# Attention A of a streaming encoder: maxima ahead of combinations, half products, transposes behind the next pair's scores, a chunked tail

## The chip, the core and the metric

The kernel runs on one core of one Trainium2 chip. A core has five engines with a queue of their own each: TensorE (PE) for matmuls, VectorE (DVE), ScalarE (ACT), GpSimd (POOL) and SyncE (SP, which here issues most DMAs). They meet only at semaphores: an instruction waits until a semaphore has reached a count, and one that has run raises a semaphore. An engine does its instructions in the order in which they were issued. The metric is the device time of one execution in microseconds; lower is better. PE's granted clock has two levels, 1.2 and 2.4 GHz; the profile gives its mean as a fraction of full speed.

## The reference, cut to what matters

One inference step of a two-layer encoder, for 1024 new frames of one request and 64 frames of another that has 256 cached ones. The first layer mixes with differential attention (A) and a causal pooling (B) side by side, the second with sliding-window attention (C); a gated convolution network follows each. The change lies in A and in the output projection behind it:

```python
def diff_core(q, k, v, lam, mask):
    s = jnp.einsum('bqhmd,bkhmd->bhmqk', q, k).astype(jnp.float32) * (A_DH ** -0.5)
    if mask is not None:
        s = jnp.where(mask, s, -jnp.inf)
    p = jax.nn.softmax(s, axis=-1)
    a = p[:, :, 0] - lam * p[:, :, 1]
    return jnp.einsum('bhqk,bkhe->bqhe', a.astype(v.dtype), v)
...
    a = (rmsnorm(a, subln) * (1.0 - lam_init)).reshape(B, S, A_WIDTH)
    p, new_pool = pool_mix(u, pool_hist, n_hist, pool_w, pool_scale)
    out = jnp.concatenate([a, p], axis=-1) @ w_out
```

A head (of four) has two sets of queries and keys, m = 0 and 1; a softmax is taken of each, and the weighted difference of both multiplies the values. A query sees the keys of its own 64-frame chunk and of all before it.

## The kernel before

Activations lie transposed, features on the partitions and the 1088 frames (1024 and 64) along the free axis, cut into chunks of 364, 364 and 360 columns (`CHUNKS`) and into nine row tiles of 128 frames, the last of 64 (`ROWS`). A product of float32 accuracy is made of three: high part times high part, high times low, low times high. So a matrix tile of 128 x 128 takes 9 matmuls over the three chunks (`products`).

**Pairs.** Attention A runs over 36 pairs of a row tile t and a head h (`PAIRS`), in the order of tiles 7, 6, 5, 4, then 8 (the 64 sample frames), then 3, 2, 1, 0. A pair of tile t has 128(t + 1) keys, one of tile 8 has 320. So p = 0 to 15 have 1024 to 640 keys, p = 16 to 19 have 320, and p = 20 to 35 have 512 down to 128. The steps of a pair, each on its engine:

- `scores(p)`, PE: scores of m = 0 and m = 1 into the banks 0 to 3 of PSUM, with a mask product at the end. Over 512 keys each m fills two banks (`two_banks`), and the next pair must wait for both exponentials of this one; at 512 and fewer, p takes banks by turns, and the scores may run one pair ahead.
- `maxes(p, [0, 1])`, DVE: the negative row maxima `nm` of both m, straight from PSUM.
- `exps(p)`, ACT: the exponentials `E` and their row sums.
- `combine(p)`, DVE: the reciprocal of the sums, a factor `cc`, and `comb`, the weighted difference.
- `probs(p)`, PE: the transposes of `comb` by blocks of 128 keys into banks 4 and 5; `probs_out(p)`, ACT: copies of them into `AT`.
- `values(p)`, PE: products with the values into bank 6; `head_out(p)`, ACT: scaled copy to `oN` and the sum of its squares.

The order of each queue is written out by hand in a loop over p. On PE, step p is `scores(p)`, a product of the pooling part if one is due, `values(p-2)`, `probs(p-1)`. On DVE it is `combine(p-1)`, `maxes(p)`, the add of such a product, splits of weights. On ACT it is `head_out(p-3)`, `exps(p)`, `probs_out(p-1)`, high parts of weights.

**Products beside the pairs.** The pooling half of the output projection needs no attention. Its 24 products (`PQ`: 8 column tiles u times 3 chunks c) of 12 matmuls each are put between the pairs: `pq_fill(j)` on PE into bank 7, `pq_add(j)` on DVE to the residual. There is only bank 7, so a product waits for the add of the one before (`pq_ev`). `PQ_AT` places 15 of them at p = 2 to 16 and four at p = 18, 20, 22 and 24; five (from `PQ_TAIL` on) are left for the tail. The weights come by two buffers; a high part is made on ACT (`pq_hi`), a low part on DVE (`pq_lo`), two tiles ahead.

**Tail.** After the last pair ACT takes the root of the mean squares, DVE the reciprocal; DVE normalises row tiles 0, 3 and 6 of `oN`, POOL the other six. For each tile t PE transposes the four heads into bank 4 or 5 by turns (t + 2 waits for `so_lo` of t), ACT makes the high part `so_hi`, DVE the low part `so_lo`. Behind the transposes of tiles 0 to 4 stands one of the five products that are left. Only when all nine tiles are done does unit 0 of the output projection begin: 36 matmuls over the attention half of the first column tile, then unit 1, and so on.

Of the kernel before, what the change touches and what calls it, by code (L numbers as in the profile page):

```python
# [25 lines left out]
ACT = mybir.ActivationFunctionType  # L26
AX_X = mybir.AxisListType.X

P = 128
D = 1024  # L30
KT = D // P
HK = KT // 2
# [14 lines left out]
RT = 9  # L47
ROWS = [P] * 8 + [DEC]
CHUNKS = [(0, 364), (364, 364), (728, 360)]
# [9 lines left out]
def build(nc, io):  # L59
    ctx = ExitStack()  # L60
    with ctx:
# [28 lines left out]
        xn0, xn1 = region_x("0", R0), region_x("1", R1)  # L90
# [69 lines left out]
        def small(name, shape, dt=F32):  # L160
            nonlocal o
            size = int(np.prod(shape[1:])) * (2 if dt == BF16 else 4)
            t = at(name, o, shape, dt)
            o += (size + 31) // 32 * 32
            return t
# [13 lines left out]
        maskL = small("maskL", [P, P], BF16)  # L179
        maskR = small("maskR", [P, 2, 256], BF16)  # L180
        epsT = small("epsT", [P, 1])
        ss = small("ss", [P, RT])
        std = small("std", [P, RT])
        rs = small("rs", [P, RT])
# [24 lines left out]
        PS = ctx.enter_context(nc.psum_tensor("PS", [P, 8, 512], F32))  # L209
# [24 lines left out]
        def S(name):  # L234

            if name not in made:
                made[name] = ctx.enter_context(nc.semaphore(name))
            return made[name]
# [101 lines left out]
        def two_banks(p):  # L340

            return KEYS[PAIRS[p][0]] > 512
# [6 lines left out]


        PQ = 3 * KT
        PQ_AT = {p: j for j, p in enumerate(list(range(2, 17)) + [18, 20, 22, 24])}
        PQ_TAIL = len(PQ_AT)

        def pq_products(j):
            u, c = j // 3, j % 3
            a, width = CHUNKS[c]
            for n in range(HK):
                x = [xn0[i][:, HK + n, a:a + width] for i in range(2)]
                for m, (w, y) in enumerate(((pqhi, x[0]), (pqhi, x[1]), (pqlo, x[0]))):  # L360
                    last = nc.tensor.matmul(PS[:, 7, 0:width], w[:, u % 2, n, :], y,  # L361
                                            start=(n == 0 and m == 0), stop=(n == HK - 1 and m == 2))
            return last
# [363 lines left out]
        def _(act):  # L727
# [125 lines left out]
            def op_first_hi(l, s):  # L853

                reached(act, l, f"op_raw{s}", 16)
                if l == 0:
                    act.wait_ge(S("st_u"), 32)
                nc.scalar.copy(whi_op[l][:, s], OUTP[l]["raw"][:, s]).then_inc(S("op_hi"), 1)

            def pq_hi(u):  # L860
                act.wait_ge(S(f"pq_raw{u % 2}"), 16 * (u // 2 + 1))
                if u >= 2:
                    act.wait_ge(S("pq_mm"), 3 * (u - 1))
                nc.scalar.copy(pqhi[:, u % 2], pqraw[:, u % 2]).then_inc(S("pq_hi"), 1)
# [44 lines left out]
            for p in range(NP_ + 3):  # L909
                if p >= 3:  # L910
                    head_out(p - 3)
                if p < NP_:
                    exps(p)
                if 1 <= p <= NP_:
                    probs_out(p - 1)
                if p < 2:
                    pq_hi(p)
                j = PQ_AT.get(p)
                if j is not None and j % 3 == 2 and j // 3 + 2 < KT:
                    pq_hi(j // 3 + 2)  # L920
                if p in (SAMPLE_DONE + 8, SAMPLE_DONE + 10):
                    op_first_hi(0, p // (SAMPLE_DONE + 10))
            act.wait_ge(S("at_ss"), NP_)
            nc.scalar.activation(rso[:, :, :], sso[:, :, :], ACT.Sqrt, scale=1.0 / P,
                                 bias=epsT[:, 0:1]).then_inc(S("so_sqrt"), 1)
# [302 lines left out]
        def _(dve):  # L1228
# [112 lines left out]
            def pq_lo(u):  # L1341
                dve.wait_ge(S("pq_hi"), u + 1)
                split_lo(pqlo[:, u % 2], pqraw[:, u % 2], pqhi[:, u % 2]).then_inc(S("pq_lo"), 1)

            def pq_add(j):
                a, width = CHUNKS[j % 3]
                dve.wait_ge(S("pq_mm"), j + 1)
                if j == 0:
                    dve.wait_ge(S("h_pool"), 5)
                h = H[:, j // 3, a:a + width]  # L1350
                tt(h, PS[:, 7, 0:width], h, ALU.add).then_inc(S("pq_ev"), 1)
# [29 lines left out]

            dve.wait_ge(S("lam"), 4)
            for p in range(NP_ + 1):
                if p >= 1:
                    combine(p - 1)
                if p < NP_:
                    maxes(p, [0, 1])
                if 1 <= p <= 2:
                    pq_lo(p - 1)
                if p in PQ_AT:  # L1390
                    pq_add(PQ_AT[p])
                j = PQ_AT.get(p - 1)
                if j is not None and j % 3 == 2 and j // 3 + 2 < KT:
                    pq_lo(j // 3 + 2)
                if p in (SAMPLE_DONE + 9, SAMPLE_DONE + 11):
                    op_first_lo(0, p // (SAMPLE_DONE + 11))

            dve.wait_ge(S("so_sqrt"), 1)
            nc.vector.reciprocal(rso[:, :, :], rso[:, :, :]).then_inc(S("so_rec"), 1)
            dve.wait_ge(S("so_rec"), 1)  # L1400
            tail = PQ_TAIL
            for t in range(RT + 1):
                if t < RT and t % 3 == 0:
                    nr = ROWS[t]
                    tt(oN[0:nr, t], oN[0:nr, t], rso[0:nr, t, :].unsqueeze(2).to_broadcast([nr, A_H, P]), ALU.mult) \
                        .then_inc(S("so_n"), 1)
                if t >= 1:
                    nr, cols = ROWS[t - 1], slice(P * (t - 1), P * (t - 1) + ROWS[t - 1])
                    dve.wait_ge(S("so_hi"), t)
                    split_lo(xn0[1][:, 0:4, cols], PS[:, 4 + (t - 1) % 2, :].rearrange("p (h r) -> p h r", h=4)[:, :, 0:nr],  # L1410
                             xn0[0][:, 0:4, cols], subg[:, 0:1]).then_inc(S("so_lo"), 1)
                if tail < PQ:
                    pq_add(tail)
                    tail += 1

            def add_residual(s, k):
                for (src, dst) in pieces(s, H[:, bass.ds(k, 1), :].rearrange("p k r -> p (k r)")):
# [372 lines left out]
        def _(pe):  # L1790
# [170 lines left out]
                                            start=b == 0, stop=b == n - 1)  # L1961
                last.then_inc(S("at_pv"), 1)

            def pq_fill(j):

                if j % 3 == 0:
                    pe.wait_ge(S("pq_lo"), j // 3 + 1)
                if j:
                    pe.wait_ge(S("pq_ev"), j)
                pq_products(j).then_inc(S("pq_mm"), 1)  # L1970

            pe.wait_ge(S("c_set"), C_ALL)
            for p in range(NP_ + 2):
                if p < NP_:
                    scores(p)
                if p in PQ_AT:
                    pq_fill(PQ_AT[p])
                if p >= 2:
                    if p == 2:
                        pe.wait_ge(S("ue_ev"), 1)  # L1980
                        pe.wait_ge(S("vc_in"), 16)
                    values(p - 2)
                if 1 <= p <= NP_:
                    if p == 1:
                        pe.wait_ge(S("kc_ev"), 3)
                    probs(p - 1)
            for t in range(RT):
                nr = ROWS[t]
                if t % 3:
                    pe.wait_ge(S("so_n_pool"), t - t // 3)  # L1990
                else:
                    pe.wait_ge(S("so_n"), t // 3 + 1)
                if t >= 2:
                    pe.wait_ge(S("so_lo"), t - 1)
                for h in range(A_H):
                    last = nc.tensor.transpose(PS[:, 4 + t % 2, h * P:h * P + nr], oN[0:nr, t, h, :], ident[0:nr, 0:nr])
                last.then_inc(S("so_tr"), 1)

                if PQ_TAIL + t < PQ:
                    pq_fill(PQ_TAIL + t)  # L2000
            pe.wait_ge(S("so_lo"), RT)

            def out_projection(o):
                t, l, x, nk = o["tag"], o["l"], o["x"], len(o["ks"])
                c0 = 8 * (o["n"] - 1)

                def unit(u, s, hi, lo, free):
                    reached(pe, l, f"{t}_lo", u + 1)
                    if free is not None:
                        pe.wait_ge(S("fin_h"), free)  # L2010
                    for n, k in enumerate(o["ks"]):
                        last = products(s, n, nk, hi[:, s, k, :], lo[:, s, k, :], x[0][:, k, :], x[1][:, k, :])
                        if n == HK - 1 and nk == KT:
                            last.then_inc(S(f"{t}_mid"), 1)
                    last.then_inc(S(f"{t}_mm"), 1)

                for s in range(2):
                    unit(s, s, whi_op[l], wlo_op[l], None)
                with pe.Fori(1, 4) as j:
                    for s in range(2):  # L2020
                        unit(2 * j + s, s, whi, wlo, c0 + 2 * j + s - 1)
# [344 lines left out]
```

## Time and profile before

| | us |
|---|---|
| median of 3 runs | 2504.02 (2503.84 to 2504.59) |
| the profiled execution | 2507.74 |
| its span, first to last instruction | 2506.0 |
| PE busy in the span | 2432.9 (97%) |
| DVE busy | 1407.8 (56%) |
| ACT busy | 811.9 (32%) |
| mean granted clock of PE | 0.979 |

Times within the span are in microseconds from its start. A busy time is the union of an engine's instructions; matmuls are pipelined and their ends are modelled, so two that follow each other overlap in the rows, and the distance of their starts is what one costs. PE's shares over a whole program hide that its stages have different limits: the pairs run from 253.65 on, the second unit of the output projection begins at 449.76.

### The profile page before, as it was taken

What the parts mean: (1) busy time and instruction counts of PE and PEld (TensorE: products, weight loads), DVE (VectorE), ACT (ScalarE), POOL (GpSimd) and SP (SyncE); (2) the same over time, 40 slices, a digit from 0 to 9 for tenths busy, and PEclk for the clock granted to TensorE, in tenths of its full rate; (3) what the DMA queues carried; (4) which work ended last, traced back from release to release, by engine and by line L of the source; (5) the groups of instructions that cost most, each with busy time, mean ns of one, the idle gap of its engine ahead of it and who ended that gap; (6) DMA issues with size and microseconds to landing.
All of it is one profiled execution on the core that took longest, in us unless ns stands there. A gap on an engine that the chain in (4) does not pass through costs nothing.

```text
span 2506.0 us, 36338 instructions
## 1 busy us (share of the span) xinstructions
PE 2432.9 (97%) x14953; PEld 2364.1 (94%) x14953; DVE 1407.8 (56%) x1993; ACT 811.9 (32%) x1402; POOL 161.6 (6%) x107
## 2 busy tenths in 40 slices
PE   8998897999999999999999899999999999999998
PEld 7997675999999999999999788899999999999998
DVE  4445665655555555555565577345555565555557
ACT  5323665332212222222145467223121222212224
POOL 3434001000000000000040000000000000000003
PEclk9999998999999999999999999899999999999999
DMA  5112100211110110111011100111111111111101
GB/s 152 52 52 72 35 10 9 68 51 51 50 50 33 39 45 33 50 50 50 18 37 45 28 1 2 34 59 59 51 50 50 33 34 50 33 50 50 50 1 73
DMA packets 107872, 110.44 MB, mean 44 GB/s; under 512 B 3160, under 2 KB 97791, under 8 KB 107788
## 3 DMA queue, kind: packets, MB, share of 16 engines
q1 hardware_dynamic: 102852, 106.81, 13.5%
q10 hardware_dynamic: 4936, 2.47, 0.4%
q8 instruction: 58, 0.95, 0.2%
q14 instruction: 26, 0.21, 0.0%
HBM read 99.92 MB, written 9.42 MB: 44 GB/s over the span
## 4 chain that ended last, share of the span: by engine, by line
PE 81%; DVE 2%; ACT 1%; issue 0%; ACTq 0%; DVEq 0%
PE PS L228 72%; PE PS L2287 3%; PE PS L2242 1%; PE PS L2270 1%; PE PS L2090 1%; PE PS L2141 1%; PE PS L361 0%; PE PS L2300 0%; PE PS L264 0%; PE PS L2102 0%; PE PS L290 0%; ACT zs_o L729 0%; DVE resid L1774 0%; DVE resid L1757 0%; ACT E L1160 0%
## 5 line engine op out<-in xcount | busy, mean ns | idle before, releaser
L228 PE MATMUL PS<-xhi,uphi_f 128*128 128x364 f32 x2064 | 456.9, 330 | 0.5 <-issue 0.5
L228 PE MATMUL PS<-xhi,uplo_f 128*128 128x364 f32 x2064 | 455.9, 329 | 0.0
L228 PE MATMUL PS<-xlo,uphi_f 128*128 128x364 f32 x2064 | 455.6, 329 | 0.0
L228 PEld LDWEIGHTS PS<-xhi,uphi_f 128*128 128x128 f32 x2064 | 358.4, 188 | 1.7 <-issue 0.7
L228 PEld LDWEIGHTS PS<-xhi,uplo_f 128*128 128x128 f32 x2064 | 358.6, 188 | 0.0
L228 PEld LDWEIGHTS PS<-xlo,uphi_f 128*128 128x128 f32 x2064 | 358.4, 188 | 0.0
L1561 DVE TENSOR_TENSOR resid<-PS,resid 128x728 f32<-128x728 f32 x320 | 216.7, 719 | 181.7 <-PE PS L228 181.7
L228 PE MATMUL PS<-hhi_f,dhi_f 128*128 128x364 f32 (+1 forms) x1008 | 222.8, 329 | 2.2 <-DVE hlo_f L1234 2.2
L228 PE MATMUL PS<-hlo_f,dhi_f 128*128 128x364 f32 (+1 forms) x1008 | 222.9, 330 | 0.0
L228 PE MATMUL PS<-hhi_f,dlo_f 128*128 128x364 f32 (+1 forms) x1008 | 222.9, 330 | 0.0
L1002 ACT COPY edge<-ext_f 128x4 f32 (+1 forms) x86 | 17.1, 199 | 531.9 <-DVE ext_f L1487 531.9
L228 PE MATMUL PS<-xhi,whi 128*128 128x364 f32 (+1 forms) x816 | 183.0, 333 | 0.4 <-DVE wlo L1234 0.4
L228 PE MATMUL PS<-xhi,wlo 128*128 128x364 f32 (+1 forms) x816 | 180.5, 330 | 0.0
L228 PE MATMUL PS<-xlo,whi 128*128 128x364 f32 (+1 forms) x816 | 180.3, 329 | 0.0
L1495 DVE SCALAR_TENSOR_TENSOR c_f<-ext_f,par,c_f 128x1090 f32<-128x1090 f32 x86 | 116.3, 1353 | 109.9 <-ACT c_f L729 109.9
L228 PEld LDWEIGHTS PS<-hhi_f,dhi_f 128*128 128x128 f32 x1008 | 175.2, 188 | 2.5 <-DVE hlo_f L1234 2.5
L228 PEld LDWEIGHTS PS<-hhi_f,dlo_f 128*128 128x128 f32 x1008 | 175.5, 188 | 0.0
L228 PEld LDWEIGHTS PS<-hlo_f,dhi_f 128*128 128x128 f32 x1008 | 175.2, 188 | 0.0
L1482 DVE COPY ext_f<-par 128x2 f32 (+1 forms) x86 | 14.5, 169 | 242.6 <-PE PS L228 242.6
L228 PEld LDWEIGHTS PS<-xhi,whi 128*128 128x128 f32 x816 | 141.4, 189 | 2.3 <-DVE wlo L1234 1.0
L228 PEld LDWEIGHTS PS<-xhi,wlo 128*128 128x128 f32 x816 | 141.9, 188 | 0.0
L228 PEld LDWEIGHTS PS<-xlo,whi 128*128 128x128 f32 x816 | 141.9, 188 | 0.0
(292 smaller groups left out, 3247.9 us busy)
## 6 DMA issues: line engine op xcount, KB each, us to landing
graw<-in_w_up SPq DMA_DIRECT2D x22, 1024.0 KB, 5.0
vraw<-in_w_up SPq DMA_DIRECT2D x22, 1024.0 KB, 5.0
draw<-in_w_down SPq DMA_DIRECT2D x22, 1024.0 KB, 5.0
wraw<-in_w_in_even SPq DMA_DIRECT2D x16, 512.0 KB, 3.9
wraw<-in_w_in_odd SPq DMA_DIRECT2D x10, 512.0 KB, 4.3
wraw<-in_w_out_odd SPq DMA_DIRECT2D x8, 512.0 KB, 4.1
out_y_prompt<-yN SPq DMA_DIRECT2D x8, 512.0 KB, 2.8
xnat<-in_x_prompt SPq DMA_DIRECT2D x3, 1024.0 KB, 6.3
```

What stands on the lines that cost most here:

```text
L228: last = nc.tensor.matmul(PS[:, 3 * s + c, 0:width], w, x[:, a:a + width], start=(k == 0 and n == 0), stop=(k == nk - 1 and n == 2))
L1002: nc.scalar.copy(edge[:, :, :, bass.ds(col, 1)], b.ext[:, s, 960:EXT].rearrange("p (a c) -> p a c", c=66)[:, :, 64:66].unsqueeze(3))
L1482: nc.vector.tensor_copy(e[:, 2 + SEQ:4 + SEQ].unsqueeze(2), par[:, 3 * l + 2, :].rearrange("p (i t) -> p i t", i=2)[:, :, bass.ds(T + FT * ...
L1495: nc.vector.scalar_tensor_tensor(out=c, in0=e[:, 1:EXT - 1], scalar=par[:, 3 * l, bass.ds(col + 44, 1)], in1=c, op0=ALU.mult, op1=ALU.add) ...
L1561: last = tt(dst, src, dst, ALU.add)
L2090: last = nc.tensor.matmul(PS[:, y_bank(c, k), 0:w], wt[:, n, col], h[:, n, a:a + w], start=(n == 0 and m == 0), stop=(n == 1 and m == 2))
L2141: last = nc.tensor.matmul(PS[:, 3 + c, 0:width], w[:, 1, k, :], y, start=(k == 0 and n == 0), stop=(k == KT - 1 and n == 2))
L2242: last = nc.tensor.matmul(PS[0:nq, 2 * v + par_, jj * 256 + c0:jj * 256 + c1], q2T[half, 2 * b + jj, rows_of(t)], keys, start=jj == 0, sto ...
L2270: last = nc.tensor.transpose(PS[0:bs, 4 + kt, i * P:i * P + nq], E2[0:nq, v, i, kt * P:kt * P + bs], ident[0:nq, 0:nq])
L2287: last = nc.tensor.matmul(PS[0:nq, 6, i * C_DH:(i + 1) * C_DH], PT2[0:bs, v, kt, i, 0:nq], vals, start=kt == kts[0], stop=kt == 1)
```

## The change

- DVE: where neither p nor p - 1 has over 512 keys (p from 17 to 35), `maxes(p)` comes ahead of `combine(p-1)`. The other pairs keep the order.
- PE: in each step `probs(p-1)` comes directly behind `scores(p)`, then the products, then `values(p-2)`.
- Products are cut into halves of 6 matmuls (`pq_half`), placed by `PQ_STEPS`: two halves at p = 2, 4, ..., 16, one at p = 3, 5, ..., 15 and at each p from 17 to 35. That makes 42 halves, 21 products; three are left for the tail. The half that begins a product waits for the add of the one before, and DVE adds in the step of the second half. `PQ_FREES` moves the preparing of weights along.
- Tail: products 21 and 22 come ahead of the transposes, product 23 behind those of tile 2. Unit 0 of the output projection is cut by chunks (`first_tile(c)`): chunk 0 behind the transposes of tile 5, chunk 1 behind those of tile 8, chunk 2 then, each as soon as its row tiles are done.
- ACT: a root of a constant (`root`) after step 36, ahead of the last two head outputs, so that the table of the root is loaded there.

```diff
+        root = small("root", [P, 1])
...
-        PQ_AT = {p: j for j, p in enumerate(list(range(2, 17)) + [18, 20, 22, 24])}
-        PQ_TAIL = len(PQ_AT)
-
-        def pq_products(j):
+        PQ_TAIL = PQ - 3
+        PQ_STEPS = sorted(list(range(2, len(PAIRS))) + list(range(2, 18, 2)))
+        PQ_AT = {p: [i for i, at_p in enumerate(PQ_STEPS) if at_p == p] for p in PQ_STEPS}
+        PQ_FREES = {PQ_STEPS[6 * u + 5]: u + 2 for u in range(KT - 2)}
+
+        def pq_products(j, ns):
...
-            for n in range(HK):
+            for n in ns:
...
+                if p == NP_:
+                    nc.scalar.activation(root[:, :], epsT[:, :], ACT.Sqrt)
...
             for p in range(NP_ + 1):
+                early = p < NP_ and not two_banks(p) and not two_banks(p - 1)
+                if early:
+                    maxes(p, [0, 1])
                 if p >= 1:
                     combine(p - 1)
-                if p < NP_:
+                if p < NP_ and not early:
                     maxes(p, [0, 1])
                 if 1 <= p <= 2:
                     pq_lo(p - 1)
-                if p in PQ_AT:
-                    pq_add(PQ_AT[p])
...
+                for q in PQ_AT.get(p, ()):
+                    if q % 2:
+                        pq_add(q // 2)
...
+            pq_add(PQ_TAIL)
             dve.wait_ge(S("so_sqrt"), 1)
...
-                if tail < PQ:
-                    pq_add(tail)
-                    tail += 1
+                if t in (0, 4):
+                    pq_add(PQ_TAIL + 1 + t // 4)
...
+            def pq_half(j, half):
+
+                if half == 0:
+                    if j % 3 == 0:
+                        pe.wait_ge(S("pq_lo"), j // 3 + 1)
+                    if j:
+                        pe.wait_ge(S("pq_ev"), j)
+                last = pq_products(j, (2 * half, 2 * half + 1))
+                if half:
+                    last.then_inc(S("pq_mm"), 1)
+
+            def first_tile(c):
+
+                if c == 0:
+                    pe.wait_ge(S("op_lo"), 1)
+                pe.wait_ge(S("so_lo"), 3 * c + 3)
+                a, width = CHUNKS[c]
+                hi, lo = whi_op[0], wlo_op[0]
+                for n, k in enumerate(OUTP[0]["ks"]):
+                    x = [xn0[i][:, k, a:a + width] for i in range(2)]
+                    for m, (w, y) in enumerate(((hi, x[0]), (hi, x[1]), (lo, x[0]))):
+                        last = nc.tensor.matmul(PS[:, c, 0:width], w[:, 0, k, :], y,
+                                                start=(n == 0 and m == 0), stop=(n == HK - 1 and m == 2))
+                if c == 2:
+                    last.then_inc(S("op_mm"), 1)
...
                 if p < NP_:
                     scores(p)
-                if p in PQ_AT:
-                    pq_fill(PQ_AT[p])
+                if 1 <= p <= NP_:
+                    if p == 1:
+                        pe.wait_ge(S("kc_ev"), 3)
+                    probs(p - 1)
+                for q in PQ_AT.get(p, ()):
+                    pq_half(q // 2, q % 2)
                 if p >= 2:
...
                     values(p - 2)
-                if 1 <= p <= NP_:
-                    if p == 1:
-                        pe.wait_ge(S("kc_ev"), 3)
-                    probs(p - 1)
+            for j in (PQ_TAIL, PQ_TAIL + 1):
+                for half in range(2):
+                    pq_half(j, half)
...
-                if PQ_TAIL + t < PQ:
-                    pq_fill(PQ_TAIL + t)
-            pe.wait_ge(S("so_lo"), RT)
+                if t == 2:
+                    for half in range(2):
+                        pq_half(PQ_TAIL + 2, half)
+                if t in (5, 8):
+                    first_tile(t // 3 - 1)
+            first_tile(2)
...
                 for s in range(2):
+                    if l == 0 and s == 0:
+                        continue
                     unit(s, s, whi_op[l], wlo_op[l], None)
```

## Rows read from the trace of the kernel before

**Rows 1.** Table of stretches: length, busy time and instructions by engine, granted clock.

```profile
267.09:350.74 83.65, 83.65 (x588) 69.96 (x588) 58.76 (x92) 51.23 (x128) 0.00 (x0) 1.00 0.07 20
350.74:415.38 64.64, 55.53 (x354) 40.17 (x353) 41.46 (x110) 47.70 (x178) 0.00 (x0) 0.89 0.03 9
415.38:449.76 34.38, 25.27 (x133) 23.34 (x133) 10.85 (x18) 8.86 (x15) 7.42 (x7) 0.80 0.00 0
```

**Rows 2.** Timeline (start, us, what) of the large pair p = 3.

```profile
273.88 1.99 PE L1926 MATMUL PS<-kT,qT 64*128 64x512 f32 x8
...
279.35 0.20 ACT L874 ACTIVATION_READ_ACCUMULATOR E<-PS,nm 128x1 f32 x1
...
279.65 0.17 DVE L1371 RECIPROCAL rsum<-sums 128x2 f32<-128x2 f32 x1 [0.92 <-ACT E L874]
...
280.16 1.28 DVE L1378 SCALAR_TENSOR_TENSOR comb<-E,cc 128x1024 f32<-128x1024 f32 x1
...
280.68 1.77 PE L1926 MATMUL PS<-kT,qT 64*128 64x512 f32 x8
```

**Rows 3.** Timeline, scores of two following small pairs (384, then 256 keys).

```profile
388.76 0.92 PE L1926 MATMUL PS<-kT,qT 64*128 64x384 f32 x4
...
391.77 0.70 PE L1926 MATMUL PS<-kT,qT 64*128 64x256 f32 x4
```

**Rows 4.** Timeline of PE in small pairs, 512 and 256 keys, first product matmul included.

```profile
372.89 0.43 PE L361 MATMUL PS<-xhi,pqhi 128*128 128x360 f32 x1
...
374.96 1.05 PE L1960 MATMUL PS<-vN,AT 128*128 128x128 f32 x8
...
375.85 0.60 PE L1944 MATMUL PS<-ident,comb 128*128 128x128 f32 x4
...
376.38 1.13 PE L1926 MATMUL PS<-kT,qT 64*128 64x512 f32 x4
...
398.81 0.68 PE L1960 MATMUL PS<-vN,AT 128*128 128x128 f32 x4 [0.22 <-ACT oN L729]
...
399.33 0.38 PE L1944 MATMUL PS<-ident,comb 128*128 128x128 f32 x2
...
399.64 0.70 PE L1926 MATMUL PS<-kT,qT 64*128 64x256 f32 x4
```

**Rows 5.** DVE by line and shape, 350 to 416: busy, mean ns | idle.

```profile
L1359 DVE TENSOR_REDUCE nm<-PS 128x1 f32<-128x512 f32 x8 | 5.1, 683 | 0.6 <-PE PS L1929 0.5
...
L1378 DVE SCALAR_TENSOR_TENSOR comb<-E,cc 128x512 f32<-128x512 f32 x4 | 3.0, 752 | 0.1
...
L1359 DVE TENSOR_REDUCE nm<-PS 128x1 f32<-128x128 f32 x8 | 1.9, 284 | 0.4 <-PE PS L1929 0.4
...
L1378 DVE SCALAR_TENSOR_TENSOR comb<-E,cc 128x128 f32<-128x128 f32 x4 | 1.4, 352 | 0.1
```

**Rows 6.** Timeline of DVE in p = 4: maxima, then the add.

```profile
282.51 2.09 DVE L1359 TENSOR_REDUCE nm<-PS 128x1 f32<-128x896 f32 x2 [1.07 <-PE PS L1929]
...
284.71 0.53 DVE L1351 TENSOR_TENSOR resid<-PS,resid 128x360 f32<-128x360 f32 x1
```

**Rows 7.** Timeline of the tail.

```profile
416.22 1.28 ACT L924 ACT_TABLE_LOAD   x1
...
419.03 1.11 PE L1996 MATMUL PS<-ident,oN 128*128 128x128 f32 x4 [3.67 <-DVE oN L1405]
...
430.06 0.74 DVE L1235 SCALAR_TENSOR_TENSOR xlo<-PS,subg,xhi 128x512 fp32r<-128x512 f32 x1
...
449.76 0.66 PE L228 MATMUL PS<-xhi,whi_op 128*128 128x364 f32 x3
```

**Rows 8.** Table of stretches again, before and after the clock falls.

```profile
392.00:402.00 10.00, 5.98 (x48) 4.28 (x47) 6.77 (x21) 8.85 (x34) 0.00 (x0) 0.99 0.10 28
402.00:412.00 10.00, 9.50 (x47) 6.67 (x47) 5.99 (x22) 7.87 (x36) 0.00 (x0) 0.50 0.09 27
```

**Rows 9.** Timeline of PE, scores of p = 1.

```profile
259.51 3.78 PE L1926 MATMUL PS<-kT,qT 64*128 64x512 f32 x8 [3.84 <-ACT E L874]
```

More of the change, by code:

```diff
@@ L917, in _ @@
                     pq_hi(p)
-                j = PQ_AT.get(p)
-                if j is not None and j % 3 == 2 and j // 3 + 2 < KT:
-                    pq_hi(j // 3 + 2)
+                if p in PQ_FREES:
+                    pq_hi(PQ_FREES[p])
                 if p in (SAMPLE_DONE + 8, SAMPLE_DONE + 10):
                     op_first_hi(0, p // (SAMPLE_DONE + 10))
+                if p == NP_:
+                    nc.scalar.activation(root[:, :], epsT[:, :], ACT.Sqrt)
             act.wait_ge(S("at_ss"), NP_)
@@ L1389, in _ @@
                     pq_lo(p - 1)
-                if p in PQ_AT:
-                    pq_add(PQ_AT[p])
-                j = PQ_AT.get(p - 1)
-                if j is not None and j % 3 == 2 and j // 3 + 2 < KT:
-                    pq_lo(j // 3 + 2)
+                for q in PQ_AT.get(p, ()):
+                    if q % 2:
+                        pq_add(q // 2)
+                if p - 1 in PQ_FREES:
+                    pq_lo(PQ_FREES[p - 1])
                 if p in (SAMPLE_DONE + 9, SAMPLE_DONE + 11):
                     op_first_lo(0, p // (SAMPLE_DONE + 11))
+            pq_add(PQ_TAIL)
             dve.wait_ge(S("so_sqrt"), 1)
@@ L1400, in _ @@
             dve.wait_ge(S("so_rec"), 1)
-            tail = PQ_TAIL
             for t in range(RT + 1):
@@ L1962, in values @@
                 last.then_inc(S("at_pv"), 1)
[L1964 to L1970, printed above, removed]
+            def pq_half(j, half):
[20 more added lines that the diff above has]
+                    last.then_inc(S("op_mm"), 1)
             pe.wait_ge(S("c_set"), C_ALL)
```

## The prediction

> **What bounds the kernel now.** I read the table of stretches first, over the part of the program that the diff touches: the 14 pairs of 1024 to 640 keys (p = 2 to 15), the 20 pairs of 512 keys and fewer with the last two steps, and the tail up to the second unit of the output projection [rows 1]. Outside these 182.67 us the code is the same. In the first stretch TensorE (PE) is busy for all of its 83.65 us, VectorE (DVE) and ScalarE (ACT) are not: PE's work is the bound, and a product taken out there is worth its length. In the second PE has 55.53 of 64.64 us, and only at a mean clock of 0.89. In the third it stands idle for 9.11 of 34.38 us.
>
> Next the timeline of a large pair, p = 3 [rows 2]. From its scores to those of p = 4 pass 6.80 us. The chain that the next scores must wait for (scores, maxima, both exponentials; a pair of this size fills all four score banks) ends at 279.55, so 5.67 us after the pair's start and 1.1 us before PE is ready. That is how much PE work can leave such a pair before the exponentials take over.
>
> Then a small pair. Before the change `combine(p-1)` comes ahead of `maxes(p)` on DVE, and PE has `values(p-2)`, in some pairs a product too, between `scores(p)` and `probs(p-1)`. So the probabilities of p-1 never depend on the scores of p, and PE's work lies beside the chain of maxima, exponentials and combination that sets the pace (about 3 us for a pair of 384 keys without a product: 388.76 to 391.77 [rows 3]).
>
> **The change part by part.** *The new cycle in the small pairs.* For p of 17 and over DVE now does `maxes(p)` ahead of `combine(p-1)`, and the maxima wait for `scores(p)`. PE does `probs(p-1)` directly behind `scores(p)`, and these transposes wait for `combine(p-1)`. Both are queues in order. So between the last score and the first transpose PE waits for both maxima and the whole combination, every time; the half product and `values(p-2)`, which could cover that, stand behind the waiting transposes. A period is a plain sum: scores + (maxima + combination) + transposes + half product + values.
>
> PE's part [rows 4]: for 512 keys values 0.89 (374.96 to 375.85), transposes 0.53, scores about 1.19 with mask and handover: 2.61 us. For 256 keys 0.52, 0.31 and 0.74: 1.57. By the number of keys this makes 2.09 for 384, 1.05 for 128, 1.83 for the sample's 320. The five sum to 9.15; four heads each, 36.6 us. A product takes 2.07 us (372.89 to 374.96), a half with its switch 1.05: 20 halves, 21.0. Together 57.6.
>
> The wait [rows 2, 5]: two maxima of 683 ns, 0.51 us from the reciprocal's start to that of the combining instruction (279.65 to 280.16), 752 ns for the latter, 0.05 handover, less 0.15 where neighbours overlap: 2.53 us at 512 keys. At 128 keys (284 and 352 ns) it is 1.33. Between them 2.13, 1.93 and 1.73 for 384, 320 and 256. Sum 9.65, times four heads 38.6 us, 1.93 a pair.
>
> To 57.6 + 38.6 come 2.6 at the front (p = 16 has the old order on DVE and two halves with an add between, and the values and transposes of the 640-key pairs run into the first steps) and 4.6 for the last two steps: last add and combination 1.4, transposes and copy 0.5, table load and dummy root 1.5, head and last values 1.2. The stretch becomes 103.4 us, 38.7 more than 64.64. The exponentials, which now can start while PE waits, and the head outputs lie under this period: ACT's chain needs less than 3 us a pair.
>
> *Products moved.* In p = 2 to 15 there were 14 products; now 21 halves run there. The seven odd pairs lose a half each, 7 times 1.04 = 7.2 us, and p = 3 comes out at 5.8, just what its chain allows. But in p = 4, 8 and 12 one product ends and the next begins, both in bank 7: the second half must wait for the add, which DVE does only behind this pair's maxima. For p = 4 the scores start at 280.68 and the maxima end at 284.60 [rows 6]; the add's 0.53 makes it about 285.2, while PE would be ready at 284.4: 0.8 lost, and less with fewer keys, 2.0 for the three. Net gain 5.2. Transposing earlier costs nothing here: the combination of p-1 (at p = 3 it ends at 281.44, 1.9 us after the exponentials [rows 2]) is ready about when the scores of p do.
>
> *The tail.* Before, PE ends the last values at 415.38, waits 3.67 us behind the transposes for normalised rows and only then finds its first product, and the output projection's unit 0 waits for all nine tiles; unit 1 starts at 449.76 [rows 1, 7]. After, two products fill the first wait, and unit 0 is cut into three chunks, two of them between transposes. PE's work at full clock: three products 6.2, nine groups of transposes 4.6, unit 0's 36 matmuls 6.2, together 17.0. What stays are the wait for the add between products 21 and 22 (0.6) and about three waits of 1.0 while ACT copies a tile and DVE takes 0.74 us to split it [rows 7], with two banks in turn: 20.6 us after the last values. Gain 13.8, of which I take 13.6. The dummy root gains nothing: its 1.28 us of table load [rows 7] move ahead of the last head output in the same serial chain (already in the 4.6); without its cover this would cost the same again. The two products that leave the tail are in this sum; of the 19 products that ran beside the pairs there are now 21, half of them in the small pairs, and those are in theirs. SP's loads of product weights hang on the same semaphores, two column tiles ahead, and are needed no sooner. POOL normalises its six tiles after the same reciprocal, ahead of which DVE now has the add of product 21; PE does product 22 meanwhile.
>
> *The clock.* Sum at full clock: -5.2 + 38.7 - 13.6 = +19.9 us. PE now stops for 1.3 to 2.5 us in each small pair. Before, PE was busy for 5.98 of the 10 us at whose end the granted clock fell from 2.4 to 1.2 GHz, and it stayed low over the next ten with 9.50 us busy [rows 8]; and behind a single wait of 3.84 us the scores took 3.78 instead of 1.99 us [rows 2, 9]. After, it has 57.6 of some 96 us to do. At the low level all the way the small pairs' PE work would cost 0.9 times 57.6, 52 us more; at the full level nothing. The rows are on both sides: the ten microseconds ahead of the fall were nearly all at full clock, and the tail, which begins at the low level and has five whole products, comes to a mean of 0.80 [rows 1], while the half products are new in most small pairs. I take a quarter, 13 us. Total +33.
>
> The Trainium skill (TensorE: Matmul & The Clock Gate, A second HAM failure mode: psum-queue depth-cycling) describes TensorE idling briefly and often between groups of matmuls, so that its clock swings between both levels. By that the sum would lie above +20 and below +72, as I have it. The fall in that stretch of short waits [rows 8] agrees; how often the clock would come back no row here shows.
>
> **The rivals.** *The clock collapses.* The small pairs run at 1.2 GHz nearly throughout: +72, some 2576 us. For it speaks the stretch that stayed low for ten microseconds [rows 8]; against it that the low level itself makes PE's work longer beside waits that stay, with half a product in every pair.
>
> *PE does not stand.* If the half product and the values ran while the transposes wait, the 38.6 of waits would vanish, and PE's work alone would set the pace: 64.8 instead of 64.64 in the middle, -18.6 in all, 2485 us. It decides the sign from a wait of 0.93 us a pair downwards (18.6 over 20 pairs). Against it: at 419.03 PE had been idle for 3.67 us behind transposes while a product whose operands were ready stood next in its queue [rows 7]. The Trainium skill (TensorE: Matmul & The Clock Gate, Part 2: What happens when you issue a matmul) says that matmuls keep their order and only weight loads are pulled ahead; the row agrees.
>
> *The waits are halved.* If the first maximum ran well under the second half's scores, or DVE's queue moved faster than these means, so that a pair waits 1 us, all the rest as summed, the result is within 0.2% of no change.
>
> *Milder.* Full clock, and the front, the last steps and the tail each some us kinder than summed: +5 to +15, about 2514 us.
>
> **How the numbers follow.** Forecast, period as a serial sum, with a clock between the levels: 0.74. Collapse 0.09, PE not standing 0.07, halved waits 0.04, milder 0.06. The profiled execution took 2507.74 us (span 2506.0), so the sum makes 2540.7; the median of the runs lies 3.7 lower, at 2504.02: 2537. The forecast's own range is 2519 (no clock loss, terms 5 kinder) to 2553 (half of PE's work at the low level, terms 5 worse). Widened towards the milder case and the lower part of the collapse: 2515 to 2562. A measurement of this kernel tells some 0.2%, 5 us, from no change. Faster 0.07, same 0.04, slower 0.89.
>
> **What would show it.** Right: in the changed profile PE's longest waits name DVE's combination as releaser, 1.3 to 2.5 us each, some 20 of them ahead of the transposes; the 384-key pairs take 5.3 us or more; DVE's maxima wait for PE in every small pair; odd large pairs take about 1 us less, p = 4, 8 and 12 about 0.8 more; the last values and the second projection unit lie some 21 us apart. Wrong: small pairs of 3 to 3.5 us, PE's matmuls of a half product starting ahead of the transposes, or no low clock at all with the total at +20. The steps most likely to be off are the clock's 13 us and the tail's three waits.

## The result and the profile after

| | before | after |
|---|---|---|
| median, us | 2504.26 (2503.84 to 2504.59, 4 runs) | 2546.35 (2544.63 to 2547.57, 4 runs) |
| the profiled execution | 2507.74 | 2546.44 |
| its span | 2506.0 | 2544.6 |
| mean granted clock | 0.979 | 0.978 |

The changed kernel is slower: 1.0168 times the time of before, 95% interval 1.0153 to 1.0184, 42.1 us by the medians and 38.6 by the two profiled spans (the profile of before lies 3.5 us above its median).

In the changed kernel the lines are shifted: scores stand in L1932, the mask product in L1935, maxima in L1363, the combination in L1382, transposes in L1950, values in L1966, products in L364, the chunks of unit 0 in L1991, the transposes of the tail in L2023. The table of stretches of the changed kernel has the same columns as [rows 1]: from and to, length, then busy time and instructions of PE, PE's weight loads, DVE, ACT and POOL, then the granted clock and the DMA's share and rate. Its first four rows are the stretches of [rows 1], with p = 2 apart from p = 3 to 15; then come the six stretches of the small pairs (p = 16; 320 keys; 512; 384; 256; 128 and the end); then six single microseconds in the sample's pairs.

```profile
265.70:275.32 9.62, 9.62 (x47) 7.17 (x47) 6.25 (x10) 4.60 (x9) 0.00 (x0) 0.69 0.18 55
275.32:348.07 72.75, 70.52 (x500) 57.68 (x500) 48.99 (x77) 45.67 (x119) 0.00 (x0) 1.00 0.04 12
348.07:471.87 123.80, 82.26 (x421) 65.17 (x421) 45.44 (x118) 52.80 (x181) 0.00 (x0) 0.81 0.02 7
471.87:492.72 20.85, 16.56 (x109) 15.50 (x108) 9.81 (x16) 7.25 (x14) 7.93 (x7) 1.00 0.00 1
...
348.07:353.99 5.92, 4.81 (x32) 3.84 (x32) 2.47 (x5) 2.76 (x11) 0.00 (x0) 1.00 0.01 3
353.99:373.85 19.86, 14.09 (x62) 10.22 (x61) 6.95 (x18) 7.38 (x28) 0.00 (x0) 0.75 0.05 13
373.85:404.63 30.78, 20.82 (x93) 14.76 (x92) 10.38 (x22) 11.59 (x34) 0.00 (x0) 0.72 0.00 1
404.63:432.43 27.80, 19.09 (x90) 16.43 (x90) 9.75 (x23) 10.02 (x32) 0.00 (x0) 0.75 0.00 1
432.43:453.35 20.92, 13.80 (x78) 11.79 (x78) 8.54 (x24) 10.40 (x35) 0.00 (x0) 0.84 0.04 13
453.35:471.87 18.52, 9.63 (x72) 8.12 (x72) 7.35 (x27) 10.65 (x41) 0.00 (x0) 1.00 0.05 15
...
355.00:356.00 1.00, 0.00 (x0) 0.00 (x0) 0.96 (x4) 0.64 (x3) 0.00 (x0) 1.00 0.00 0
356.00:357.00 1.00, 0.34 (x4) 0.25 (x4) 0.57 (x2) 0.48 (x2) 0.00 (x0) 1.00 0.00 0
357.00:358.00 1.00, 1.00 (x4) 1.00 (x4) 0.00 (x0) 0.37 (x2) 0.00 (x0) 0.50 0.00 0
358.00:359.00 1.00, 1.00 (x5) 1.00 (x5) 0.00 (x0) 0.00 (x0) 0.00 (x0) 0.50 0.00 0
359.00:360.00 1.00, 1.00 (x6) 1.00 (x5) 0.53 (x1) 0.62 (x1) 0.00 (x0) 0.50 0.00 0
...
361.00:362.00 1.00, 0.62 (x4) 0.06 (x2) 0.35 (x1) 0.74 (x3) 0.00 (x0) 1.00 0.00 0
```

Against [rows 1]: the small pairs take 123.80 us instead of 64.64, the tail 20.85 instead of 34.38. The large pairs from p = 3 on take 72.75; before they took 76.86 (273.88 to 350.74). With 2.8 more in p = 2 (9.62 against 6.79, at a clock of 0.69 in a profile where it happened to be low there), and 1.4 and 4.4 less in the unchanged code ahead of p = 2 and behind the tail, this is the whole difference: -1.4 + 2.8 - 4.1 + 59.2 - 13.5 - 4.4 = +38.6. The three stages that the change means to alter make +41.6 of it. The rest changes from one profile to the next: from unit 1 to the end, where all kernels have the same instructions, the twelve profiles of this document lie between 2051.7 and 2056.3 us, and p = 2 took 6.8, 8.2 to 8.4 or 9.6 us.

The waits of PE from 250 to 520 us: who waited for whom, us in total, times, longest.

```profile
PE PS L1950 <- DVE comb L1382: 38.9, 21, 2.5
...
PE PS L364 <- DVE resid L1355: 3.1, 5, 0.6
...
PE PS L1966 <- ACT oN L732: 2.0, 1, 2.0
```

The first row is the new cycle, called the ring below: the transposes on PE wait for the combination, which stands behind the maxima on DVE, which wait for the scores, which stand ahead of the transposes on PE. The timeline shows it: two sample pairs and a pair of 128 keys.

```profile
356.67 0.39 PE L1950 MATMUL PS<-ident,comb 64*128 64x64 f32 x3 [1.92 <-DVE comb L1382]
356.99 0.67 PE L364 MATMUL PS<-xhi,pqhi 128*128 128x360 f32 x1
357.45 0.50 PE L364 MATMUL PS<-xlo,pqhi 128*128 128x360 f32 x1
357.75 0.50 PE L364 MATMUL PS<-xhi,pqlo 128*128 128x360 f32 x1
...
363.54 0.39 PE L1950 MATMUL PS<-ident,comb 64*128 64x64 f32 x3 [1.92 <-DVE comb L1382]
...
460.88 0.49 PE L1932 MATMUL PS<-kT,qT 64*128 64x128 f32 x4
...
461.43 0.49 DVE L1363 TENSOR_REDUCE nm<-PS 128x1 f32<-128x128 f32 x2 [0.35 <-PE PS L1935]
...
462.34 0.35 DVE L1382 SCALAR_TENSOR_TENSOR comb<-E,cc 128x128 f32<-128x128 f32 x1
462.75 0.33 PE L1950 MATMUL PS<-ident,comb 128*128 128x128 f32 x1 [1.34 <-DVE comb L1382]
...
463.92 0.38 PE L1966 MATMUL PS<-vN,AT 128*128 128x128 f32 x2
464.23 0.49 PE L1932 MATMUL PS<-kT,qT 64*128 64x128 f32 x4
...
471.41 0.46 PE L1966 MATMUL PS<-vN,AT 128*128 128x128 f32 x2 [2.04 <-ACT oN L732]
```

Scores, maxima of these scores, combination of the pair before, its transposes, half product, values, next scores: nothing of it overlaps, and the pair takes 464.23 - 460.88 = 3.35 us. The single microseconds show what comes on top: in the wait the granted clock is 1.00 while PE does nothing; as the work begins it falls to 0.50, and the products start 0.30 us apart (357.45, 357.75) instead of some 0.17 at full clock. By the time the clock is up again, PE is at the end of its work and waits once more. So it goes behind twelve of the fifteen waits from p = 17 to 31; behind the three that end at 402.14, 441.20 and 451.54, and in the 128-key pairs, the clock stays at 1.00, and in one wait (392 to 394) it stays at 0.50.

### The profile page after: what moved, and what is told of

Same layout as the page of the kernel before. It is cut to its first block, busy times and chain, and to the rows that moved or that the text cites. A ratio compares the mean times of both kernels' runs of the same rounds, so it can differ in the third digit from the quotient of the medians.

```text
span 2544.6 us, 36339 instructions
## 1 busy us (share of the span) xinstructions
PE 2441.7 (96%) x14953; PEld 2369.6 (93%) x14953; DVE 1406.9 (55%) x1993; ACT 814.1 (32%) x1403; POOL 161.8 (6%) x107
## 4 chain that ended last, share of the span: by engine, by line
PE 91%; DVE 4%; ACT 2%; issue 1%; POOL 1%; DMA 0%; ACTq 0%; POOLq 0%; DVEq 0%
PE PS L229 76%; PE PS L2319 2%; PE PS L364 2%; PE PS L1932 2%; PE PS L1966 1%; PE PS L2274 1%; PE PS L2302 1%; PE PS L1950 1%; PE PS L2122 1%; DVE nm L1363 1%; PE PS L2173 1%; DVE comb L1382 1%; ACT zs_e L806 1%; PE PS L1863 0%; PE PS L2332 0%
```

## The experiments

Theory A: the ring of both new orders, and the clock's answer to its waits, costs the time. Theory B: the half products in the small pairs do. Theory C: PE's new order does so alone. "The stretch" below runs from the scores of p = 16 to the start of the last values (123.34 us in the changed kernel at a clock of 0.81), "the tail" from there to unit 1 (21.31 at 1.00).

**1. Combinations first again, all else as changed.**

```diff
-                early = p < NP_ and not two_banks(p) and not two_banks(p - 1)
+                early = False
```

> Only DVE's order goes back: the combination of p-1 ahead of the maxima of p in every pair; PE's order, the half products and the tail stay as changed. Theory A (the loss is the ring: transposes behind the scores on PE and maxima ahead of the combination on DVE, with a low clock that these waits bring): the ring is open, a small pair takes the larger of PE's work (3.2 us at 384 keys) and the chain of maxima, exponentials and combination (3.0); the 20 pairs and their end take about 66 instead of 123.8 us, the whole 2485 to 2497 us. Theory B (the half products in the small pairs are the loss, whatever the order): no more than 10 us better than the change, over 2535. Theory C (PE's order alone is the loss, since the transposes stand ahead of the work that could cover them): over 2530, with waits of some 2 us for the combination still there.

Measured 2492.82 us (2491.13 to 2493.79), 0.9953 [0.9936, 0.9970] of before. The stretch takes 69.01 us at a clock of 1.00. PE's waits for the combination are down to 4.8 us in 7. Time and waits are as A had them (2485 to 2497 us). B falls: the half products are all still there.

```profile
PE PS L1950 <- DVE comb L1382: 4.8, 7, 1.2
```

**2. and 3. PE's old order alone, and both old orders** (this edit together with that of 1). The transposes go behind the values again:

```diff
                 if p < NP_:
                     scores(p)
-                if 1 <= p <= NP_:
...
-                    probs(p - 1)
                 for q in PQ_AT.get(p, ()):
                     pq_half(q // 2, q % 2)
...
                     values(p - 2)
+                if 1 <= p <= NP_:
...
+                    probs(p - 1)
```

> Only PE's order goes back: scores of p, halves, values of p-2, transposes of p-1; DVE still does the maxima ahead of the combination. Theory A: half product and values cover most of the wait (1.8 of 2.1 us at 384 keys, 1.9 of 2.5 at 512), a 384-key pair takes 3.5 us, the 20 pairs about 70 us; with some 3 us more lost where a product is split, 2490 to 2502 us. Theory B: over 2535. Theory C: as fast as with both orders old, some 2490.

> Both orders go back; half products and the chunked tail stay. Theory A: within 8 us of the run with DVE's order alone put back, since either order alone opens the ring: 2484 to 2500 us, faster than the kernel before by the tail's 13 us less what the splits cost. Theory B: over 2535, no better than the change.

Measured 2495.77 us (2494.77 to 2498.07), 0.9965 [0.9953, 0.9978], and 2493.74 us (2492.12 to 2494.46), 0.9957 [0.9941, 0.9974]. Both lie where A had them. The four kernels make a square:

| | PE old order | PE new order |
|---|---|---|
| DVE combination first | 2493.74, stretch 65.35 | 2492.82, stretch 69.01 |
| DVE maxima first | 2495.77, stretch 70.06 | 2546.35, stretch 123.34 |

The stretches of the four, by column from the top:

```profile
348.64:413.99 65.35, 61.34 (x418) 47.35 (x418) 46.10 (x119) 49.72 (x180) 0.00 (x0) 0.99 0.05 13
348.07:418.13 70.06, 63.79 (x419) 47.80 (x418) 44.63 (x119) 49.71 (x180) 0.00 (x0) 0.99 0.04 13
...
347.91:416.92 69.01, 61.09 (x418) 47.34 (x418) 45.95 (x118) 49.60 (x180) 0.00 (x0) 1.00 0.04 13
348.07:471.41 123.34, 81.80 (x418) 64.71 (x418) 45.44 (x118) 52.51 (x180) 0.00 (x0) 0.81 0.02 7
```

PE's order alone adds 3.7 us to the stretch, DVE's alone 4.7, both together 58.0. (What PE's order alone costs there it gives back elsewhere: from p = 3 to p = 16 it takes 72.78 us instead of 74.18, and its tail 22.77 at a clock of 0.93 instead of 25.05 at 0.82.) So C falls too: neither is at fault by itself. Only with both does a transpose of p - 1 wait for something that waits for the scores of p.

**4. and 5. The wait filled.** To tell the waits' length from what the clock makes of them, PE gets work that it can do in the wait. The products go to a score bank whose exponentials are done, and nobody reads them.

```diff
+                if p < NP_ and not two_banks(p) and not two_banks(p - 1):
+                    for m in range(2):
+                        pe.wait_ge(S(f"at_exp{m}"), p)
+                    for _ in range({512: 4, 384: 3, 320: 3, 256: 2, 128: 2}[KEYS[PAIRS[p][0]]]):
+                        nc.tensor.matmul(PS[:, (p + 1) % 2, 0:512], ident[:, :], kT[:, 0, 0:512], start=True, stop=True)
                 if 1 <= p <= NP_:
```

> The change with 2 to 4 more float32 matmuls of 128 x 128 by 128 x 512 between the scores of p and the transposes of p-1 in the pairs from 17 on, into a score bank that has been read; nothing reads what they write. They are shorter than the wait that stands there. Theory A: the waits for the combination end where they ended, but the granted clock stays at 2.4 GHz, and the 20 pairs come down from 123.8 us to about 104: 2522 to 2532 us although PE does more. If the clock loss is not due to the waits: the same or slower than the change, 2546 or more.

Measured 2538.35 us (2535.33 to 2539.23), 1.0134 [1.0117, 1.0151]: faster, but short of the 2522 to 2532 that were expected. The clock is at 1.00 in the stretch, which takes 112.15 us. Three extra products took 2.84 us where 1.92 had been waited, so the sets were longer than the waits that they fill:

```profile
353.58 2.84 PE L2004 MATMUL PS<-kT,ident 128*128 128x512 f32 x6
```

The second of the two has one or two fewer in every pair (2, 2, 2, 1 and 1 by the same keys).

> The change with fewer extra matmuls behind the scores of the pairs from 17 on: two of 128 x 512 (0.9 us each, as the run before showed) at 512, 384 and 320 keys, one at 256 and 128, so that each set ends inside the wait. Nothing reads what they write. Theory A (clock loss from the waits): with the clock at 2.4 GHz all the way the 20 pairs and their end take 102 to 105 us instead of 123.8, the whole 2522 to 2530 us; where so few matmuls don't hold the clock, up to 2540. If the waits were not behind the clock loss: 2545 or more.

Measured 2527.84 us (2525.52 to 2528.82), 1.0093 [1.0078, 1.0109]: inside the 2522 to 2530 that were expected. PE does more, and the program is 18.5 us faster than the changed kernel. Timeline and table of stretches of this kernel:

```profile
355.25 0.39 PE L1950 MATMUL PS<-ident,comb 64*128 64x64 f32 x3
355.57 0.43 PE L364 MATMUL PS<-xhi,pqhi 128*128 128x360 f32 x1
355.84 0.33 PE L364 MATMUL PS<-xlo,pqhi 128*128 128x360 f32 x1
356.01 0.33 PE L364 MATMUL PS<-xhi,pqlo 128*128 128x360 f32 x1
```

```profile
346.65:450.03 103.38, 91.34 (x479) 57.18 (x478) 45.46 (x118) 52.54 (x180) 0.00 (x0) 1.00 0.03 8
```

The same matmuls at the same place in the ring start 0.17 us apart. The stretch is 103.38 us at a clock of 1.00, 19.96 less than 123.34: that is the clock's part. The rest of the ring is still there: 103.38 against 65.35. The program gains a little less than the stretch, since this kernel's tail has a clock of 0.86 and takes 24.07 us instead of 21.31.

**6. The old tail** on the kernel with both old orders: products 21 to 23 behind the transposes of tiles 0 to 2, unit 0 whole, no early root; the halves stay.

```diff
-            pq_add(PQ_TAIL)
...
-                if t in (0, 4):
-                    pq_add(PQ_TAIL + 1 + t // 4)
+                if PQ_TAIL + t < PQ:
+                    pq_add(PQ_TAIL + t)
...
-            for j in (PQ_TAIL, PQ_TAIL + 1):
-                for half in range(2):
-                    pq_half(j, half)
...
-                if t in (5, 8):
-                    first_tile(t // 3 - 1)
-            first_tile(2)
+            pe.wait_ge(S("so_lo"), RT)
```

> Both orders old and the tail old as well (the three products behind the transposes of tiles 0 to 2, unit 0 whole behind all nine tiles, no early root); only the half products in their new places stay. If the chunked tail is worth what its stretch shows (20.9 against 34.4 us, of which 4.5 are the two products that left): 9 us more than with both orders old and the new tail, 2500 to 2506 us, that is about the time of the kernel before. If the projection behind the tail had hidden it anyway: 2494, as with the new tail.

Measured 2499.95 us (2498.16 to 2502.11), 0.9984 [0.9975, 0.9993]: the new tail is worth 6.2 us by medians, less than the 9 that were expected. Here is the tail of this kernel, then that of kernel 3:

```profile
412.13:444.07 31.94, 23.42 (x110) 20.79 (x111) 10.06 (x16) 9.14 (x17) 7.42 (x7) 0.73 0.00 1
...
413.99:439.04 25.05, 20.76 (x111) 19.47 (x111) 9.96 (x16) 7.54 (x16) 7.42 (x7) 0.82 0.00 1
```

Behind the same pairs the new one is 6.9 us shorter. Ahead of it the early root makes the last values of kernel 3 wait 2.27 us instead of 0.77, so that 5.4 of the 6.9 are left in these profiles. Both tails are slowed by the clock. So of the 13.5 us between before and after about half is put down to the tail's order; the rest, two products fewer and the clock (1.00 throughout the tail of the changed kernel), was not taken apart by a run.

**7. No split product in an even pair** (on the kernel of 1: two halves at p = 2, 5, ..., 23, so that both belong to the same product, one at the others).

```diff
-        PQ_STEPS = sorted(list(range(2, len(PAIRS))) + list(range(2, 18, 2)))
+        PQ_STEPS = sorted(list(range(2, len(PAIRS))) + list(range(2, 24, 3)))
```

> As the run with DVE's order alone put back, but the pairs with two halves are p = 2, 5, 8, ..., 23, so that no pair ends one product and begins the next. Splits cost (about 1 us each at p = 4, 8, 12 and 16 in the changed kernel): 2487 to 2491 us, against 2492.8. If the halves that move to the small pairs cost there what the splits gave: within 1 us of it.

Measured 2490.13 us (2488.36 to 2493.06), 0.9944 [0.9930, 0.9955], 2.7 below kernel 1, as expected. From p = 3 to p = 16 it takes 67.82 us instead of 72.78; two halves fewer there are 2.1 of these 4.96 (at 1.04 each), which leaves 2.9 for the waits of the three splits. The two halves lengthen the stretch by 1.25, to 70.26.

**8. No early root** (on the kernel of 1).

```diff
-                if p == NP_:
-                    nc.scalar.activation(root[:, :], epsT[:, :], ACT.Sqrt)
```

> As the run with DVE's order alone put back, without the early root of a constant. If moving the table load gains nothing, since the same serial chain carries it: within 1.5 us of 2492.8, and the time from the copy of the last transposes to the root of the mean squares the same within 0.3 us. If it takes 1.28 us out of the chain: that time, and the whole, 1.3 us longer.

Measured 2488.56 us (2488.27 to 2489.81), 0.9941 [0.9928, 0.9955]: 4.3 faster than kernel 1, and both expectations missed it. The timeline of kernel 1, then of kernel 8:

```profile
414.32 0.33 PE L1950 MATMUL PS<-ident,comb 128*128 128x128 f32 x1 [1.17 <-DVE comb L1382]
...
415.03 1.28 ACT L926 ACT_TABLE_LOAD   x1
416.32 0.20 ACT L926 ACTIVATE root<-epsT 128x1 f32<-128x1 f32 x1
416.43 0.35 ACT L732 ACTIVATE oN<-PS,rsum 128x128 f32<-128x128 f32 x1
...
416.92 0.77 PE L1966 MATMUL PS<-vN,AT 128*128 128x128 f32 x2 [2.04 <-ACT oN L732]
...
417.79 0.51 PE L364 MATMUL PS<-xlo,pqhi 128*128 128x364 f32 x1
418.10 0.51 PE L364 MATMUL PS<-xhi,pqlo 128*128 128x364 f32 x1
```

```profile
412.29 0.33 PE L1948 MATMUL PS<-ident,comb 128*128 128x128 f32 x1 [1.18 <-DVE comb L1380]
...
413.39 0.46 PE L1964 MATMUL PS<-vN,AT 128*128 128x128 f32 x2 [0.55 <-ACT oN L732]
...
413.86 0.32 PE L364 MATMUL PS<-xlo,pqhi 128*128 128x364 f32 x1
414.02 0.33 PE L364 MATMUL PS<-xhi,pqlo 128*128 128x364 f32 x1
...
414.71 1.28 ACT L926 ACT_TABLE_LOAD   x1
```

With the root, the load stands ahead of a head output that frees the bank of the last values: PE waits 2.04 us instead of 0.55, and behind the longer wait the clock is at the low level (products 0.31 us apart, 417.79 and 418.10, instead of 0.16). Without it the load runs while PE has two products. From the last transposes to unit 1 pass 25.37 us with the root (414.32 to 439.69) and 22.41 without (412.29 to 434.70): 2.96, half of it the wait, half the clock. Of the 5.2 us between these two profiles another 1.46 lie in p = 2 (8.22 us against 6.76), where both have the same instructions; so the 4.3 by medians are more than the load is seen to cost.

**9. Neither splits nor root** (7 and 8 together), and **10. the changed kernel without the root alone**, with the edits shown.

> The kernel with combinations first on DVE, doubles of halves shifted to p = 2, 5, ..., 23 as in the run without splits, and no early root. If the two savings are separate, it is the run without the root (2488.6 us) less what removing the splits gave (2.4 us by medians): 2486, between 2484.5 and 2488. Rival: the 4.3 us without the root were a chance of where the clock fell, and then it comes out at 2489 to 2491, no better than the run without splits.

> The changed kernel with all of its orders, only the early root left out. Theory: the table load of 1.28 us ahead of the last head output costs what PE waits longer for it (2.04 us instead of some 0.55, as in the pair of kernels with the old DVE order), 1.5 us, and beyond that only what the clock does behind the wait. In the changed kernel's profile the clock is 1.00 in the three microseconds before and after the last values, while with the old DVE order it was 0.50 in the three behind it, so here only the 1.5 are there: 2544.9 us, between 2543 and 2546. Rival: the whole 4.3 us come from the load itself, whatever the clock: 2542 or less. Second rival: the load is neutral, as predicted: 2546 to 2547.5.

Kernel 9: 2486.85 us (2485.28 to 2487.18), 0.9926 [0.9913, 0.9940], the fastest of all: 17.4 us under before by medians (2504.26), 59.5 under the changed kernel. It is where the sum of the two savings was expected. Kernel 10: 2540.32 us (2538.62 to 2543.43), 1.0144 [1.0129, 1.0160], 6.0 below the changed kernel. The forecast of 2543 to 2546 missed; by its number the time is that of the first rival (2542 or less), which put the whole saving down to the load. The trace does not bear that rival out. At the place of the load it has what the forecast said: the last values of kernel 10 wait 0.55 us, and from the last transposes to unit 1 pass 22.37 us (464.42 to 486.79) instead of 23.91 (468.81 to 492.72), 1.54 less. The other 4.4 of the profile lie ahead of it, 1.4 by the start of p = 3 and 3.0 in the ring at a clock of 0.83 instead of 0.81, where both programs have the same instructions: the clock falls behind ten of the fifteen waits from p = 17 to 31, in the changed kernel behind twelve. Why it came out a little better there stays open. The four runs lie together and apart from those of the changed kernel, so it isn't the chance of one execution; and the kernel before took 2504.48 us when timed beside kernel 10 and 2504.26 beside the changed kernel, so it isn't that everything ran faster there.

## Why the prediction was right, point by point

The forecast was 2537 us, slower; 2546.35 is in the range and in the likeliest case's own range, 9 us above the value. (The upper end of that range is summed 2 us short: 20 + 26 + 5 above 2504 is 2555, not 2553.) By the two spans the sum gave +33 and +38.6 came: the clock took 7.4 more, the large pairs and the tail 1.2, and p = 2 with the unchanged code 3.0 less, which changes from one profile to the next.

- **The ring** came as forecast, each wait by itself above all: 1.92, 2.54, 2.15, 1.74 and 1.34 us at 320, 512, 384, 256 and 128 keys, where 1.93, 2.53, 2.13, 1.73 and 1.33 were summed. That the totals agree as well as they do (38.6 us predicted, 38.9 measured) is in part luck: 20 waits were counted, there are 19 of the kind (37.2 us, p = 17 to 35), and two other waits make up the rest (0.48 in p = 16, 1.18 behind the last pair). At full clock the stretch was to be 103.4; with the short filler, which keeps the clock up, it is 103.38 to the start of the last values (0.46 more to their end). Here too errors cancel: p = 16 takes 5.92 us instead of the 7.4 that its terms make, and the sample pairs behind it and those of 384 keys and fewer take 0.4 to 1.0 more for each row tile than summed. The square of kernels 1 to 3 shows that it takes both orders.
- **The clock** is the term that was mis-sized: 13 us were taken, a quarter of the way between the two levels, and 123.80 - 103.4 = 20.4 were lost. The mechanism was right; the quarter was a choice between two bounds that no row supported. What it left out is when the clock is low: mostly on the work, while the full level falls on the waits. So of the 52 us that the low level all the way would cost, 20.4 were paid, 0.39 instead of 0.25. From p = 17 on only the 128-key pairs all kept 1.00. The Trainium skill (TensorE: Matmul & The Clock Gate, A second HAM failure mode: psum-queue depth-cycling) has TensorE's clock swing where it idles briefly and often between groups of matmuls; the rows at 355 to 362 agree.
- **The large pairs.** Predicted -5.2, measured -4.1 from p = 3 on. The odd pairs gave 7.0 of the 7.2. The splits at p = 4, 8 and 12 cost 0.93, 0.96 and 1.07, together 3.0 instead of 2.0: "less with fewer keys" was wrong. Kernel 7 gives 2.9 for them. p = 2 is apart: with the same code it took 9.62 us at a clock of 0.69 in the changed kernel's profile and 6.75 at 1.00 in kernel 10's.
- **The tail** takes 20.85 us, predicted 20.6. The wait for the add is 0.63 (0.6 were taken), the three waits for a split tile are 1.2 each (1.0). That the clock would be at 1.00 here was not argued, only summed so; the same tail took up to 25.17 us in other kernels. That the profile of before had its tail at a clock of 0.80 is part of the 13.5; in kernel 6 against 3 the new tail is worth 6.2.
- **The dummy root** "gains nothing", it was said, since its load only moves within one serial chain. It costs: 1.5 us where the clock stays up, 3.0 where the longer wait brings it down. The chain was not one chain: the load could lie under two products of PE at its old place, while at its new one PE waits for ACT.
- **The rivals.** PE does stand (38.9 us of waits), so 2485 fell; the waits were not halved; the clock did not collapse throughout (0.81, not 0.50), nor stay full.

## What to carry to other kernels

Two reorderings that are each nearly free can close a ring: follow what a queue's first waiting instruction hangs on through the other queues, back to its own, before changing both. Price a wait on PE by the work behind it too: a gap of 1.3 to 2.5 us in each pair cost 38 us in itself (103.38 against 65.35) and 20 more because the work behind it ran at half clock. A load that is made early should lie where its engine has nothing that others wait for, even if this is later.

## What was not expected of the hardware

- The granted clock was at 1.00 in the very microseconds in which PE stood, and at 0.50 in those in which it worked (355 to 360 us), and so in most pairs of 320 to 256 keys, though not in all; useless matmuls in the gap made the program 18.5 us faster.
- An extra product of 128 x 128 by 128 x 512 took 0.95 us at full clock (three of them 2.84; the profile counts two matmul instructions for each), where a matmul of the pooling products (360 or 364 columns) starts 0.17 us behind the one before. The operands differ in type: plain float32 in the extra products, float32r in the others.
- The same tail took 21.3 us at a clock of 1.00 in the changed kernel and in kernels 8, 9 and 10, 22.8 or 22.9 at 0.93 in kernels 1 and 7, 24.07 at 0.86 in kernels 4 and 5, and 25.05 and 25.17 at 0.82 in kernels 3 and 2. In kernels 8 to 10 the last values wait 0.55 us for the head output, in the seven others 2.0 to 2.3 us. Among these seven only the changed kernel kept the full clock behind the long wait; PE had been busy for 81.80 of its stretch of 123.34 us, and for 61.34 of 65.35 in kernel 3. Why the clock falls behind the one wait and not behind the other is not explained here.
